# Two modulation slabs of layer 2 loaded at the start of layer 1's expert stage

### What is the reference?

```
for i in range(DEPTH):
    mod   = silu(c)    @ w_ada[i] + b_ada[i]      # w_ada[i]: 1024 x 6144
    mod_c = silu(c_ctx) @ w_ada[i] + b_ada[i]
    sh1, sc1, g1, sh2, sc2, g2 = split(mod, 6)
    u = layer_norm(x) * (1 + sc1) + sh1           # the first columns of mod
    f, fc = token_mixer(u, uc, ...)
    x = post_norm(ALPHA * x + g1 * f, ...)
    u2 = layer_norm(x) * (1 + sc2) + sh2
    m = moe(u2, ...)                              # routed: top 8 of 64 experts, + shared
    x = post_norm(ALPHA * x + g2 * m, ...)
```

### Which lines change?

Slabs 0 and 1 of layer 2 are asked for right after the first weights of the third expert slot, at the start of layer 1's expert stage: slab 0 at once, slab 1 once VectorE has copied the first gathered tokens. Slabs 2 and 3 still come after the stage. Slab 1 takes the place of the router's scratch, so the gate values `gat` move out of it; the diagonals move to the place of the gathered tokens, and the folded rows (`wide_part`) to the place of the experts' hidden values. Slabs 2 and 3 land in the second and third expert slot, so the first half of the first tile's results has no slab to wait for, and the other three halves wait for slab 2 or 3. VectorE reads the modulation columns after the second tile's post-norm, not before the first tile.

```diff
--- before.py
+++ after.py
@@ -266,8 +266,6 @@
         u2T = carve(KD * 4 * P).rearrange("p (k t) -> p k t", k=KD)
         macc = carve(4 * D).rearrange("p (t n) -> p t n", t=4)
         AW = KD * ADA_W
-        wide_at = {0: [ada_at + b * AW for b in range(4)], 1: [u2T_at] + [b * 6 * D for b in range(3)]}
-        wide = {l: [arena[:, o:o + AW].rearrange("p (k n) -> p k n", n=ADA_W) for o in wide_at[l]] for l in range(DEPTH)}
         xg_at = used[0]
         xg = [carve(D) for _ in range(2)]
         xTe_at = used[0]
@@ -277,16 +275,17 @@
         hT = [carve(2 * P).rearrange("p (k t) -> p k t", k=2) for _ in range(2)]
         ysb_at = used[0]
         ysb = [carve(D) for _ in range(2)]
+        gat = carve(4 * TOPK).rearrange("p (t j) -> p t j", t=4)
         ln2_at = used[0]
         ln2x = carve(2 * D).rearrange("p (b n) -> p b n", b=2)
-        diag = [arena[:, o:o + ON_PE * P].rearrange("p (j q) -> p j q", j=ON_PE)
-                for o in (ln2_at, ln2_at + ON_PE * P, xg_at, xg_at + ON_PE * P)]
-        part_at = {0: ada_at + 4 * AW, 1: ln2_at + 2 * ON_PE * P}
+        diag = [arena[:, xg_at + i * ON_PE * P:xg_at + (i + 1) * ON_PE * P].rearrange("p (j q) -> p j q", j=ON_PE) for i in range(4)]
+        wide_at = {0: [ada_at + b * AW for b in range(4)], 1: [u2T_at, ln2_at, 6 * D, 12 * D]}
+        wide = {l: [arena[:, o:o + AW].rearrange("p (k n) -> p k n", n=ADA_W) for o in wide_at[l]] for l in range(DEPTH)}
+        part_at = {0: ada_at + 4 * AW, 1: xTe_at + 2 * D}
         wide_part = {l: [arena[:, part_at[l] + b * ADA_W:part_at[l] + (b + 1) * ADA_W] for b in range(2)] for l in range(DEPTH)}
         rw = carve(KD * NE).rearrange("p (k e) -> p k e", k=KD)
         rbias = carve(NE)
         msk = carve(4 * NE).rearrange("p (t e) -> p t e", t=4)
-        gat = carve(4 * TOPK).rearrange("p (t j) -> p t j", t=4)
         gdiag = [arena[:, o:o + D] for o in (xTe_at, xTe_at + D)]
         onep = [arena[:, o:o + D].rearrange("p (j q) -> p j q", j=TOPK) for o in (xTe_at, xTe_at + D, ysb_at, ysb_at + D)]
         onec = [arena[:, ln2_at + i * TOPK * HALF:ln2_at + (i + 1) * TOPK * HALF].rearrange("p (j c) -> p j c", j=TOPK) for i in range(4)]
@@ -588,6 +587,12 @@
                     down_in(pair[b], b)
                 sp.wait_ge(s["shared_y"], of(l, "shared_y", nt))
                 up_in(expert_of(0, 2), 2)
+                if l == 0:
+
+                    params(1)
+                    modulation(1, 0)
+                    sp.wait_ge(e[l]["xt_dve"], 2)
+                    modulation(1, 1)
                 with sp.Fori(0, STEPS // UNR) as ii:
                     for u in range(UNR):
                         i = ii * UNR + u
@@ -610,11 +615,9 @@
                                 down_in(pair[b], b)
                 if l == 0:
 
-                    params(1)
-                    modulation(1, 0)
                     ups = sp.snap(n * 2 + 2)
                     sp.wait_ge(e[l]["up"], ups)
-                    for j in range(1, ADA_WIDE[1]):
+                    for j in range(2, ADA_WIDE[1]):
                         modulation(1, j)
             for i in range(NT):
                 sp.wait_ge(e_comb[1], 2 * i + 2)
@@ -1913,8 +1916,6 @@
                     for j in range(ON_PE):
                         i_ = V.tensor_scalar(diag[i][:, j, :], ident, gat[:, i, j:j + 1], None, ALU.mult)
                     i_.then_inc(e_diag, 1)
-                if l == 0:
-                    first_modulations(1)
                 for i in range(nt):
                     t = MOE_TILES[l][i]
                     done = i + 1 + (nt0 if l else 0)
@@ -1935,6 +1936,7 @@
                     i_.then_inc(e_comb[l], 1)
                     dve.wait_ge(e_comb[l], 2 * i + 2)
                     if l == 0 and i == 1:
+                        first_modulations(1)
                         for t in range(NT):
                             norm(lnx[:, t, :], xres[:, TILES[1][t], :], t_lnx.sem)
                 dve.sem_inc(s_lnrow_free, 1)
@@ -2032,8 +2034,8 @@
                     if i >= 2:
                         gp.wait_ge(e_comb[l], 2 * (i - 2) + 1)
                     for h, ranks in enumerate((slice(0, 4), slice(4, 8))):
-                        if l == 0 and i < 2:
-                            gp.wait_ge(s_ada_mm, wide_no(1, (1, 2, 3, 3)[2 * i + h]) + 1)
+                        if l == 0 and i < 2 and i + h:
+                            gp.wait_ge(s_ada_mm, wide_no(1, 2 + i) + 1)
                         if i or l:
                             gp.wait_ge(e_yin[h], 16 * (i + (nt0 if l else 0)))
                         gp.dma_start(yall[i % 2][:, ranks, :],
```

### What did one profiled run look like?

One profiled execution on the slowest core, in us unless ns is written; L12 is line 12 of the kernel. 1 busy time (PEld: TensorE's weight loads), 2 busy tenths in 40 slices (PEclk: granted clock), 3 DMA queues, 4 the chain that ended last, 5 costly groups with the idle time before them and its releaser, 6 DMA issues. The chain is left out here.

```text
span 2931.5 us, 35099 instructions
## 1 busy us (share of the span) xinstructions
PE 2625.8 (90%) x11348; PEld 1649.1 (56%) x11348; DVE 995.2 (34%) x2285; ACT 495.9 (17%) x964; POOL 345.7 (12%) x448
## 2 busy tenths in 40 slices
PE   6999999999988999899999786999997699999994
PEld 4876888877874343344333374877786333343431
DVE  1334814519256111111111475242914411111114
ACT  1222311312231111111111022132211011111110
POOL 0001300003002111212111000000300111111210
PEclk9999999999998999999999887999997799999997
DMA  8762444435343999999998741763432599999993
GB/s 298 244 201 96 146 133 132 144 108 162 104 141 136 382 410 406 407 395 412 405 411 349 319 132 49 241 226 109 154 115 105 200 400 395 387 398 389 382 374 138
DMA packets 293117, 742.93 MB, mean 253 GB/s; under 512 B 33176, under 2 KB 207904, under 8 KB 238240
## 3 DMA queue, kind: packets, MB, share of 16 engines
q1 hardware_dynamic: 264672, 666.11, 60.4%
q0 software_dynamic: 28352, 75.56, 6.6%
HBM read 735.12 MB, written 52.58 MB: 269 GB/s over the span
## 5 line engine op out<-in xcount | busy, mean ns | idle before, releaser
L709 PE MATMUL psum<-arena 128*128 128x256 f32 x1984 | 455.8, 391 | 19.2 <-ACT arena L1164 12.9
L1067 PE MATMUL psum<-arena 128*64 128x512 f32 x1472 | 365.0, 641 | 78.7 <-DMA arena<-in_w 78.5
L709 PEld LDWEIGHTS psum<-arena 128*128 128x128 f32 x1984 | 386.9, 197 | 75.8 <-ACT arena L1164 13.8
L942 PE MATMUL psum<-arena 128*128 128x512 f32 x832 | 375.5, 596 | 0.0
L1910 DVE COPY arena<-psum 128x512 f32<-128x512 f32 x92 | 63.6, 692 | 612.7 <-PE psum L954 308.7
L1067 PEld LDWEIGHTS psum<-arena 128*64 128x64 f32 x1472 | 113.2, 146 | 264.4 <-issue 258.6
L942 PEld LDWEIGHTS psum<-arena 128*128 128x128 f32 x832 | 152.5, 193 | 155.2 <-issue 155.2
L717 PE MATMUL psum<-arena 128*128 128x256 f32 (+1 forms) x1088 | 230.3, 374 | 5.0 <-ACT arena L1164 5.0
L1367 ACT ACTIVATE arena<-psum 128x512 f32<-128x512 f32 x92 | 55.0, 597 | 1051.8 <-PE psum L954 588.0
L717 PEld LDWEIGHTS psum<-arena 128*128 128x128 f32 x1088 | 201.7, 197 | 31.3 <-ACT arena L1164 5.2
L954 PE MATMUL psum<-arena 128*128 128x512 f32 x416 | 196.3, 616 | 5.8 <-DVE arena L1724 3.6
(11 more groups left out here) (302 smaller groups left out, 2599.8 us busy)
## 6 DMA issues: line engine op xcount, KB each, us to landing
arena<-in_w SPq DMA_DIRECT2D x414, 1024.0 KB, 13.1
arena<-in_w_in SPq DMA_DIRECT2D x92, 1024.0 KB, 5.0
arena<-in_w_ada SPq DMA_DIRECT2D x32, 1024.0 KB, 7.6
arena<-results POOLq DMA_DIRECT2D x12, 2048.0 KB, 10.0
arena<-in_w_br_ssm SPq DMA_DIRECT2D x24, 768.0 KB, 4.3
arena<-in_w_ada SPq DMA_DIRECT2D x8, 2048.0 KB, 16.9
arena<-cumulated SPq DMA_DIRECT2D x36, 384.0 KB, 4.0
arena<-in_w_br_four SPq DMA_DIRECT2D x12, 1024.0 KB, 5.0
```

The costliest lines, as they stand in the source:

```text
L709: last = mm(o[:, a, :], w[:, k, a * P:(a + 1) * P], rhs[:, k, :], start=first and k == 0, stop=final and k == ks - 1, skip_group_check=True)
L942: last = mm(o.rearrange("p (a n) -> p a n", a=2), lhs(k), w[:, k, :, :], start=k == 0, stop=k == KD - 1)
L1067: last = mm(bank[0][c, :].rearrange("p (a n) -> p a n", a=2), xTe[0][:, k, c], w13[b][:, k, :, :], start=k == 0, stop=k == KD - 1)
```

### How long did it take before?

| what | value |
|---|---|
| median of 3 runs | 2922.55 us (2921.49 to 2928.73) |
| profiled execution, its own time | 2933.35 us |
| span of its trace | 2931.5 us |
| mean granted clock of TensorE | 0.948 |
| TensorE matmul busy | 2625.8 us (90%) |
| VectorE busy | 995.2 us (34%) |
| expert weights | 414 issues of 1024 KB, 13.1 us from issue to landing |
| modulation slabs of 2 MB | 8 issues, 16.9 us from issue to landing |
| results read back, 2 MB | 12 issues, 10.0 us from issue to landing |

### What was predicted before the run?

It took the full DMA queue of slabs and results behind the expert stage to hold up TensorE, and the stage itself to be bound by its weight stream: 2922.5 - 14 + 2, about 2910.5 us, range 2904 to 2917 us.

### Did it help?

About level: a run takes 0.45% less time than it did.

The changed kernel takes 2912.06 us (median of 4 runs, 2910.98 to 2915.21), the kernel before, beside it, 2925.43 us (median of 4 runs, 2921.49 to 2928.73; the forecast counts from 2922.55, the median of three of them). The ratio is 0.9955, with a 95% interval of 0.994 to 0.997: 13.4 us less. Two later batches had the kernel before at 2924.50 us (21 runs) and 2923.94 us (9 runs); beside the second of these the changed kernel took 2913.05 us (5 runs), 10.9 us less.

The account below looks back on a forecast made before the run.

Parts of the forecast that it names:

- The DMA is full in the gap, and 4 MB less is 10 us less: Behind the expert stage, TensorE idles 11.93 us with DMA at 449 GB/s; removing two slabs saves some 10 us.
- the chain of products: Before layer 2's mixer: slabs 2 and 3 land while slabs 0 and 1 are multiplied; sums could start near 1631.
- The second half of the first tile's results lands near 1636: Before the first sum: this half, asked for behind slab 2's product about 1627.4, lands near 1636.
- The results of the next tile, asked for 14 us sooner, keep up: During the sums, at 10.4 us a tile: next tile's results, asked for about 14 us sooner, keep up.
- The columns cost VectorE 0.4 us before the fourth sum and hide: Before the fourth sum: VectorE's read of the modulation columns costs 0.4 us and hides.
- The slabs delay the gathers at the head by 2 us: Head of the expert stage: the 4 MB delay the token gathers, and with them the whole stage, by 2 us.
- The 4 MB go where the DMA is nearly idle: Head of the expert stage: the slabs go where DMA moves 23 GB/s at 946 and 0 at 956.
- Nothing behind it changes: Behind the stretch from expert stage to layer 2's mixer, which loses 13 to 14 us, nothing changes.

### Why was the prediction right, and which steps of it missed?

The forecast was 2910.5 us: 14 us off behind layer 1's expert stage and 2 us added at its head, from 2922.5. Measured were 2912.06 us, 13.4 us less than the kernel before beside it (2925.43), and 10.9 us less in a later batch. The mechanism was right; that the number came so close is in part luck, as misses offset each other: the stretch behind the stage lost 13.0 us and not 14, the head cost 0.9 us and not 2, and the median that the forecast started from was 2.9 us below that of the runs beside the changed kernel.

**The main cause** is the queue of transfers behind layer 1's expert stage, four modulation slabs of 2 MB (slabs 0 to 3) and the expert results that are read back. Before, TensorE stood idle for 11.93 us until slab 3, the last, landed at 1639.9; in the changed kernel that slab lands at 1618.8 and is not waited for. From the first slab product to the transposes that open layer 2's mixer it takes 58.4 us instead of 71.4. With the slabs asked for late again, and everything else of the change kept, the kernel took 2927.0 us, where the one before beside it took 2924.5: the new buffer places, the looser waits of the results and the later read of the columns together bring nothing. Seven small parameter loads moved to the head with the slabs; before, they held slab 0's issue back by 3.2 us, and no run separates their part.

**"The DMA is full in the gap, and 4 MB less is 10 us less": right in kind, mis-sized.** Slab 3 came not 10 but 21 us earlier (1618.8 for 1639.9): it was asked for 4.6 us sooner, and landed 14.6 instead of 31.1 us after its issue. What the forecast left out is that the results leave the way of the slabs too. Before, both 2 MB halves of the first tile's results, asked for 15.3 and 18.6 us after slab 3, landed ahead of it, at 1634.6 and 1639.6; in the changed kernel the first half is asked for at 1623.23, when slab 3 is there. So 8 MB are gone from ahead of it and not 4; at the 408 to 449 GB/s that the DMA moved there from 1618 to 1635 that is an estimate of 19 to 21 us. No run moved the results alone. The Trainium skill, "DMA: Bandwidth & Descriptors", section "Queues, rings and completion order", says that each DMA engine takes turns between the queues it has work for, a packet at a time. The trace agrees, in so far as two transfers of GpSimd's queue landed ahead of a slab that SyncE had asked for at least 15 us before them.

**What the forecast did not see is that one slab was enough.** With slab 0 alone at the head and slabs 1 to 3 behind the stage, the kernel took 2913.4 us. Slab 3 then lands at 1626.7, and TensorE reaches it at 1630.2. As the changed kernel's trace reads, the gain is bounded by where TensorE and GpSimd leave their loops (first product at 1619.50, first half of the results asked for at 1623.23), and the DMA stands at a share of 0.22 and 0.37 from 1618 to 1626; no run moves these two points. The forecast reached the right sum because it set the start of the sums by the chain of products (1631; measured 1632.70, with the first product 2 us later in that trace), and not by the 10 us.

**"The second half of the first tile's results lands near 1636": 3 us late, without cost.** Asked for at 1628.27, it landed at 1638.7. The first sum ran without a wait; the products that read this half are the last third of it, from about 1639.7 on (an estimate: two thirds of 10.54 us behind 1632.70).

**"The results of the next tile, asked for 14 us sooner, keep up": nearly.** They were asked for 10.8 and 4.7 us sooner (1633.10 and 1639.23 for 1643.88), each half behind the landing of the same half of the first tile, and the sums waited 0.54 and 0.97 us for results.

**"The columns cost VectorE 0.4 us before the fourth sum and hide": wrong.** The read is short, but it stands behind the second tile's post-norm (1666.98, for 1645.53 before), and the fourth sum, which is now early enough, waits for it: 1.65 us in one trace, 3.43 us in another, and 3.64 us in that of the kernel with the slabs in mid stage. With the columns read ahead of the first tile, and the rest of the change kept, the fourth sum waited 1.8 us for results instead. From the first sum to the transposes it then took 43.3 and 43.5 us in two traces, where four traces with the late read and early slabs took 45.2 to 46.9: the later read is a loss of 1.6 to 3.5 us inside the gain. By the timed runs it is 4.1 us (2909.0 against 2913.1 for the changed kernel beside it), with overlapping intervals.

**"The slabs delay the gathers at the head by 2 us": an over-estimate.** From the end of the shared expert to the first transposes behind the first pair it takes 23.6 us for 22.7, 0.9 us more; the five traces with a slab at the head lie between 23.6 and 24.5 us, the three without between 22.7 and 22.9. TensorE waited 2.33 us for the second gather of tokens, where before it waited 0.87 us in that place, but the products of the first pair of experts behind it took 7.98 us instead of 8.83. The expert stage behind the head was not touched, 658.5 us in both.

**"The 4 MB go where the DMA is nearly idle": right, and it matters.** With the two slabs asked for in mid stage, where the DMA moved 405 GB/s in the kernel before, TensorE once waited 13.95 us for expert weights, the stage took 6.8 us longer, and the kernel took 2921.3 us: most of the gain was given back. The stage gave back 6.8 us and not the whole 10 us that 4 MB were counted for.

**"Nothing behind it changes": no run contradicts it.** The traces have 12.1 us less in this stretch, the medians 13.4 us and, in the later batch, 10.9 us. The 22.4 us between the two spans had to be set aside; 9 us of it lie in layer 2's mixer, in a trace of the kernel before whose execution (2933.35 us) was slower than all its timed runs.

### What carries over to other kernels?

When a chain waits for the last of several loads, compare each load's landing with the time at which its user could start, and move only as many as it takes: here the first slab moved, with the small parameter loads beside it, brought 13.6 us (2927.0 to 2913.4 us), the second 1.3 us at most. Count among the loads ahead of the last one also those of other queues that are asked for after it: 4 MB of results landed ahead of a slab asked for 15 us before them. Move it to a stretch in which the DMA is idle in the windows and not merely hidden behind busy engines; in a full stretch the same 4 MB cost the stage 6.8 us. And when a chain gets shorter, read again every wait that used to end long before: the column read that was free before held up the fourth sum by 1.65 to 3.64 us.

### What did the runs show of the hardware?

The time from issue to landing of the last of several 2 MB loads in a row was 14.6 us with two of them, 20.2 with three, and 25.5 and 31.1 us with four; the step between the last two goes with the 2 MB results read of GpSimd's queue, one of which landed ahead of the slab in the one case and two in the other. It is not the whole delay: the issue of the third of four such loads held SyncE for 4.0 and 5.0 us, where that of the first took 0.6 us, so the fourth was also asked for later.

The last product of the expert stage and the last sum ran at times at a lower granted clock. Eight matmuls took 5.39 us in the changed kernel instead of 3.70:

```profile
1607.92 3.70 PE L954 MATMUL psum<-arena 128*128 128x512 f32 x8 [0.69 <-DVE arena L1907]
...
1609.90 5.39 PE L957 MATMUL psum<-arena 128*128 128x512 f32 x8 [0.69 <-DVE arena L1910]
...
1610.00:1614.00 4.00, 4.00 (x6) 1.70 (x7) 0.00 (x0) 0.00 (x0) 0.00 (x0) 0.57 1.01 343
```

The last line is a window of the changed kernel, with a mean granted clock of 0.57: most of it at the lower of the two levels, 1.2 GHz and not 2.4. Why it fell there and not in every run is not shown, as TensorE was busy ahead of it in both kernels but for gaps of 1.59 and 0.69 us. It cost nothing here: from the start of these eight matmuls to the first slab product it took 9.6 us in all eight traces, whether they ran in 3.7 us (four traces) or in 5.4 us (four traces); the idle time behind them, for which the profile shows no wait, was 5.9 us in the one case and 4.2 us in the other.
